# GpSimd scales and rotates the latent queries' rotary parts, in two halves of heads

## The edit

The two calls of `rotate_q` leave DVE. POOL gets a function of the same name: it waits for the squares of its half (`latent_squared`, since the gain is multiplied in place), does the same seven operations on the same tiles, and counts in a new semaphore `q_rotated`. POOL's order becomes: rotation of half 0, root of queries half 0, root of keys half 0, rotation of half 1, root of queries half 1, root of keys half 1. DVE waits for `q_rotated` of 1 before the first staging and of 2 before the staging of pair 2. The rotation of the keys' part uses another corner of `rtmp`.

```diff
@@ DVE @@
-            q4 = qm.rearrange("p a (h n) -> p a h n", n=192)[:, :, :, P:192]
-            gain_q = pe_gain[:, 0:1, :].unsqueeze(1).to_broadcast([P, TT, HD // 2, 64])
-            wide = [rope[:, n, :, :].unsqueeze(2).to_broadcast([P, TT, HD // 2, 32]) for n in range(2)]
-
...
-            def rotate_q(half):
-                heads = slice(4 * half, 4 * half + 4)
-                link(dve.tensor_tensor(q4[:, :, heads, :], q4[:, :, heads, :], gain_q, ALU.mult))
-                rotate(q_pe[:, :, heads, :], q4[:, :, heads, :], rtmp[:, :, heads, :], wide[0], wide[1])
...
-            rotate(k_pe[:, :, :], kpe, rtmp[:, :, 0, :], rope[:, 0, :, :], rope[:, 1, :, :])
+            rotate(k_pe[:, :, :], kpe, rtmp[:, :, HD - 1, :], rope[:, 0, :, :], rope[:, 1, :, :])
             work("g")
             sum_q(0)
-            work("gg")
-            rotate_q(0)
-            work("g")
+            work("ggg")
             pl.step("block", 7)
             sum_k(0)
             work(A2)
...
+            dve.wait_ge(q_rotated, 1)
             stage_mla(0, 0)
             stage_mla(0, 2)
             work("aa")
...
             sum_q(1)
             sum_k(1)
             work("aa")
-            rotate_q(1)
             sums_mla(0)
...
                     dve.wait_ge(norm_given, pl.at("norm", 2))
                     pl.step("norm", 2)
+                    dve.wait_ge(q_rotated, 2)
                     stage_mla(0, 4)
@@ POOL @@
-            for half in range(2):
-                half_root(0, half)
-                half_root(16, half)
+            q4 = qm.rearrange("p a (h n) -> p a h n", n=192)[:, :, :, P:192]
+            gain_q = pe_gain[:, 0:1, :].unsqueeze(1).to_broadcast([P, TT, HD // 2, 64])
+            wide = [rope[:, n, :, :].unsqueeze(2).to_broadcast([P, TT, HD // 2, 32]) for n in range(2)]
+
+            def rotate_q(half):
+
+                pool.wait_ge(latent_squared, 2 * half + 2)
+                heads = slice(4 * half, 4 * half + 4)
+                x, tmp, dst = q4[:, :, heads, :], rtmp[:, :, heads, :], q_pe[:, :, heads, :]
+                pl.link(pool.tensor_tensor(x, x, gain_q, ALU.mult))
+                pool.tensor_tensor(dst[:, :, :, 0:32], x[:, :, :, 0:32], wide[0], ALU.mult)
+                pool.tensor_tensor(dst[:, :, :, 32:64], x[:, :, :, 32:64], wide[0], ALU.mult)
+                pl.link(pool.tensor_tensor(tmp, x[:, :, :, 32:64], wide[1], ALU.mult))
+                pl.link(pool.tensor_tensor(dst[:, :, :, 0:32], dst[:, :, :, 0:32], tmp, ALU.subtract))
+                pl.link(pool.tensor_tensor(tmp, x[:, :, :, 0:32], wide[1], ALU.mult))
+                pool.tensor_tensor(dst[:, :, :, 32:64], dst[:, :, :, 32:64], tmp, ALU.add).then_inc(q_rotated, 1)
+
+            pool.wait_ge(pe_in, 32)
+            rotate_q(0)
+            half_root(0, 0)
+            half_root(16, 0)
+            rotate_q(1)
+            half_root(0, 1)
+            half_root(16, 1)
```

More of the change, by code:

```diff
@@ L353, in build @@
         head_out, head_scaled, head_oT, head_high, head_done = (sem("head_" + n) for n in ("out", "scaled", "oT", "high", "done"))
+        q_rotated = sem("q_rotated")
         latent_copied, latent_squared, pe_ready = sem("latent_copied"), sem("latent_squared"), sem("pe_ready")
```

## What the kernel has to compute

```python
q_m = (rms_norm(cq, g_q_a[l]) @ w_q_b[l]).reshape(b, s, H_MLA, QK_HEAD)          # 8 heads of 128 + 64
kv = (rms_norm(ckv, g_kv_a[l]) @ w_kv_b[l]).reshape(b, s, H_MLA, QK_NOPE + V_MLA)
k_nope, v_m = kv[..., :QK_NOPE], kv[..., QK_NOPE:]
k_m = jnp.concatenate([k_nope, jnp.broadcast_to(k_pe[:, :, None, :], ...)], axis=-1)
q_m = rope_tail(rms_norm(q_m, g_q_mla[l]), cos, sin)
k_m = rope_tail(rms_norm(k_m, g_k_mla[l]), cos, sin)
b_out = latent_attention(q_m, k_m, v_m).reshape(b, s, MLA_WIDTH)
```

## The kernel as it stood

| what | value |
|---|---|
| median of 3 runs | 2230.77 us (2227.85 to 2232.64) |
| the profiled execution's own time | 2234.22 us |
| its span, first to last instruction | 2232.4 us |
| PE busy | 2134.4 us, 96% |
| DVE busy | 1510.5 us, 68% |
| ACT busy | 953.2 us, 43% |
| POOL busy | 164.9 us, 7% |
| mean granted TensorE clock | 0.983 |

### One profiled run, no edit

How to read it: one execution, slowest core, us unless ns; L and a number is a source line. 1 busy time by engine, 2 the same in 40 slices (tenths; PEclk the granted TensorE clock), 3 DMA queues, 4 the chain that set the end, 5 groups by cost and what they waited for, 6 DMA issues and landing times.

```text
span 2232.4 us, 26077 instructions
## 1 busy us (share of the span) xinstructions
PE 2134.4 (96%) x9598; PEld 1700.8 (76%) x9598; DVE 1510.5 (68%) x1659; ACT 953.2 (43%) x1232; POOL 164.9 (7%) x227
## 2 busy tenths in 40 slices
PE   6989997878899999999999999999999999999998
PEld 3448886666788888888888888887887878888887
DVE  4668987877777755555555555489878888865554
ACT  2115446543444444334444454434444444444443
POOL 2000012200000000000000007030202000000000
PEclk9999999899899999999999999999999999999999
DMA  9989981568688866567666566655555555557654
GB/s 341 416 343 328 375 299 44 173 217 332 235 287 280 269 192 187 193 193 213 190 187 190 196 207 208 181 177 168 166 149 167 181 184 168 189 185 245 188 189 151
DMA packets 223263, 490.19 MB, mean 220 GB/s; under 512 B 15322, under 2 KB 17728, under 8 KB 221872
## 3 DMA queue, kind: packets, MB, share of 16 engines
q1 hardware_dynamic: 218080, 467.20, 63.5%
q0 software_dynamic: 4112, 17.16, 2.3%
q10 hardware_dynamic: 960, 4.35, 0.5%
HBM read 482.35 MB, written 6.29 MB: 219 GB/s over the span
## 4 chain that ended last, share of the span: by engine, by line
PE 81%; DVE 8%; DMA 7%; ACT 2%; issue 1%; POOL 0%; DVEq 0%; SPq 0%; ACTq 0%; PEldq 0%; POOLq 0%
PE psum L565 73%; DMA ring<-in_w_ada 5%; DVE w_lo L1850 2%; DVE acc L1872 1%; DMA raw<-in_w_gate 1%; DMA raw<-in_w_out 1%; DVE acc_b L1872 1%; ACT w_hi L1226 1%; PE psum L621 1%; PE psum L947 1%; PE psum L987 1%; PE psum L522 1%; PE psum L755 1%; PE psum L606 0%; PE psum L1196 0%
## 5 line engine op out<-in xcount | busy, mean ns | idle before, releaser
L1850 DVE TENSOR_TENSOR w_lo<-raw,w_hi 128x1024 fp32r<-128x1024 f32 x666 | 819.1, 1237 | 567.0 <-ACT w_hi L1226 556.7
L1226 ACT ACTIVATE w_hi<-raw 128x1024 fp32r<-128x1024 f32 (+1 forms) x666 | 701.3, 1056 | 1000.1 <-PE psum L565 850.6
L565 PE MATMUL psum<-w_hi,x_hi 128*128 128x512 f32 (+1 forms) x1920 | 761.5, 397 | 19.9 <-DVE w_lo L1850 19.8
L565 PE MATMUL psum<-w_lo,x_hi 128*128 128x512 f32 (+1 forms) x1920 | 748.8, 390 | 0.0
L565 PE MATMUL psum<-w_hi,x_lo 128*128 128x512 f32 (+1 forms) x1920 | 747.9, 390 | 0.0
L565 PEld LDWEIGHTS psum<-w_hi,x_hi 128*128 128x128 f32 x1920 | 362.2, 189 | 104.9 <-DVE w_lo L1850 18.4
L565 PEld LDWEIGHTS psum<-w_lo,x_hi 128*128 128x128 f32 x1920 | 362.2, 189 | 76.1
L565 PEld LDWEIGHTS psum<-w_hi,x_lo 128*128 128x128 f32 x1920 | 362.8, 189 | 73.1 <-issue 1.2
L565 PE MATMUL psum<-w_hi,f_hi 128*128 128x512 f32 x352 | 137.7, 391 | 0.0
L565 PE MATMUL psum<-w_lo,f_hi 128*128 128x512 f32 x352 | 137.1, 389 | 0.0
L565 PE MATMUL psum<-w_hi,f_lo 128*128 128x512 f32 x352 | 137.0, 389 | 0.0
(11 more groups left out here) (382 smaller groups left out, 1806.8 us busy)
## 6 DMA issues: line engine op xcount, KB each, us to landing
raw<-in_w_in SPq DMA_DIRECT2D x264, 512.0 KB, 4.3
ring<-in_w_ada SPq DMA_DIRECT2D x132, 512.0 KB, 6.3
raw<-in_w_gate SPq DMA_DIRECT2D x88, 512.0 KB, 3.7
raw<-in_w_up SPq DMA_DIRECT2D x88, 512.0 KB, 3.8
raw<-in_w_down SPq DMA_DIRECT2D x88, 512.0 KB, 3.6
raw<-in_w_out SPq DMA_DIRECT2D x64, 512.0 KB, 4.2
raw<-in_w_ada SPq DMA_DIRECT2D x60, 512.0 KB, 4.7
raw<-in_w_branch SPq DMA_DIRECT2D x48, 512.0 KB, 4.3
```

The lines of the kernel that those rows point to most:

```text
L565: last = pe.matmul(pair(b)[:, a, 0:width], x[:, k, cut], w[:, s, kk, 0:width], start=(u == 0 and kk == 0 and n == 0), stop=(u == units - 1 ...
L1226: act.activation(w_hi[:, s, :, 0:width], raw[:, r, :, 0:width], ACT.Copy).then_inc(hi_ready, 1)
L1850: dve.tensor_tensor(w_lo[:, s, :, 0:width], raw[:, r, :, 0:width], w_hi[:, s, :, 0:width].bitcast(F32), ALU.subtract).then_inc(raw_used, 1)
```

## A guess before measuring

PE bounds the kernel, busy 96% of the span, so the change acts only where PE waits, in latent attention. 0 (half 0) + 4.7 (staging) - 1.2 (off DVE) = +3.5 us: 2234.3 us, range 2229 to 2238.

## Measured

New time over old: 1.0017, so close to no change.

| | before | after |
|---|---|---|
| median of 20 runs | 2231.57 us | 2235.53 us |
| lowest and highest | 2226.93 to 2234.26 us | 2230.67 to 2238.59 us |
| ratio, 95% interval | | 1.0017 (1.0010 to 1.0024) |
| span of the profiled execution | 2232.4 us | 2233.6 us |
| POOL busy | 164.9 us | 180.5 us |

By the ratio the change costs 3.8 us (2.2 to 5.4); the two medians lie 3.96 us apart. The forecast was +3.5 us.

The account below looks back on a forecast made before the run.

Parts of the forecast that it names:

- the likeliest case: Whole kernel: a change within 0.2% (4.5 us), reading as no change, given 0.62.
- Half 0 costs nothing: POOL's first rotation, before the keys' root: costs 0, between 0 and 0.5 us.
- the forecast's worst case: Half 0 on POOL: each of four DVE units "g" costs 1.2 us; queries' root ends at 425.6.
- Half 1 is beside the staging and makes it 4.7 us later: First attention staging: DVE and POOL take turns, so staging ends at 434.9 instead of 430.2; range 1.0 to 5.4 us.
- POOL's work is 5.0 us: Seven rotation operations per half on POOL: 5.0 us from nearest rows, 10 us at the upper end.
- The second rival: POOL's rotation takes longer than the nearest rows, 6.0 us or more a half; +5.5 us, 2236.3 us; chance 0.25.
- 1.2 us come back at pair 1's maximum: Half 1 off DVE: at most 1.2 us gained at pair 1's maximum, then PE's scores bound.
- The clock: Scores of pair 0: longer PE idling keeps its clock low longer; +1.0 us more, 2235.3 us; chance 0.10.
- Its own sign: Profile after: PE's output projection beginning 3 to 4 us later.
- No collision: First staging: POOL loses each turn or operations do not collide; 2229.6 to 2230.6 us; chance 0.15.

Follow-up runs that it names:

- e2: The change with the rotation of half 1 put back on DVE, only half 0 on POOL; ratio to the kernel before 0.9999 (0.9989 to 1.0008).
- e3: The change with the rotation of half 0 put back on DVE, only half 1 on POOL; ratio to the kernel before 1.0019 (1.0010 to 1.0028).
- e4: The kernel before plus seven POOL operations on spare data right behind the keys' root; ratio to the kernel before 1.0023 (1.0013 to 1.0034).
- e1: The change with POOL's rotation of half 1 waiting until both first stagings are counted; ratio to the kernel before 0.9994 (0.9985 to 1.0003).
- e9: The change with POOL's rotation of half 1 waiting for the maxima of pair 0; ratio to the kernel before 1.0016 (1.0006 to 1.0025).
- the old path: Kernels with half 1's rotation on DVE and no POOL reading beside the staging; first output matmul 48.4 to 50.8 us after staging began, mean 49.4.
- e10: The change with half 1's rotation deferred until both first stagings are counted, run again; ratio to the kernel before 0.9996 (0.9985 to 1.0007).
- r3: The kernel before, unchanged, profiled a third time; first output matmul 50.8 us after the staging began.
- e5: The change with 36 and 8 unused matmuls on PE during its waits; ratio to the kernel before 1.0009 (1.0000 to 1.0018).

## Afterwards

### Why the prediction was right

The time was: +3.5 us forecast, +3.8 us (2.2 to 5.4) measured, within 0.2% as the likeliest case had it. The prediction had held so small a difference to be out of reach of a measurement; the interval of twenty runs, 1.0010 to 1.0024, excludes that nothing changed. By its steps:

- *Half 0 costs nothing.* Right (e2). The rotation took longer than its own 5.0 us, as foreseen for turns with the units "g": in the change's POOL timeline below it lasts from 411.33 to 419.14, 7.8 us against at most 10.2 allowed for. POOL then idled 0.64 us ahead of the keys' root; the forecast's worst case had it 0.5 us late.

```profile
411.33 1.29 POOL L2923 TENSOR_TENSOR proj<-proj,pe_gain 128x512 f32<-128x512 f32 x1 [16.00 <-ACT squares L1465]
...
418.41 0.73 POOL L2929 TENSOR_TENSOR q_pe<-q_pe,rtmp 128x256 f32<-128x256 f32 x1
...
422.65 1.16 POOL L2910 TENSOR_SCALAR head_stats<-head_stats 128x8 f32<-128x8 f32 x1 [0.64 <-DVE head_stats L2174]
```

- *Half 1 is beside the staging and makes it 4.7 us later.* The mechanism was right (e3, e4, e1), the size was not: 3.7 us. The term took seven POOL operations, 5.0 us, less 0.05 us each for the overlap of successive instructions. There were six in the way, since one staging operation passed in a link's gap and the last POOL operation came behind the last of DVE. And the overlap was four times as large: the first wait was 1.06 us where POOL's gain takes 1.27 us with nothing in its way, the others 0.52 us where a product takes 0.72 us (e9), each 0.20 or 0.21 us less. 1.27 + 5 x 0.72 - 6 x 0.2 = 3.7.
- *POOL's work is 5.0 us.* Undersized. With nothing in the way it is 1.27 + 6 x 0.72 = 5.6 us (e9). By itself that would have made the staging later than forecast; the two errors of the point above were larger. The second rival wanted 6.0 us or more and did not come. The 1.96 of the Trainium skill, "GPSIMD Engine Reference", section 3.1, is a little nearer than the 1.5 that was read from plainer tiles: 5.6 over 3.2 is 1.75.
- *1.2 us come back at pair 1's maximum.* 1.3 to 1.6 us (change and e4, e1 and e2). What bounds it then was foreseen too: DVE waits for PE's scores, forecast 2 us and measured 1.90 us in the change:

```profile
449.51 0.69 DVE L2197 TENSOR_REDUCE small<-psum 128x2 f32<-128x512 f32 x1 [1.90 <-PE psum L850]
```

- *The clock,* the third rival, priced at +1.0 us and with a chance of 0.10. This is the step that failed, hidden by the 4.7. Its own sign was there: the output projection was to begin 3 to 4 us later, and between the two profiles it begins 2.3 us later, because both are at the low level. The rival was argued on a profile in which the low level was there already, and asked only whether it would last longer. It is the other way: before, the level was low in two of the five profiles with the old path, and the long wait made it low every time. From the high level the change adds 3.7 (staging) + 2.4 (clock) - 1.3 to 1.6 (rotation) = 4.5 to 4.8 us, 53.1 - 48.5 = 4.6 in the profiles. The kernel before is 0.9 us above its high level on the average of the five profiles with the old path (49.4 - 48.5), which leaves 1.5 us of the 2.4 and makes 3.8.
- *No collision,* the first rival, fell with the first two rows of DVE after.

So the forecast landed by luck, by two errors that nearly cancel: the collision a microsecond too large, and the clock, worth 1.5 us on the average, left at nothing.

### What to carry to other kernels

An operation moved to an idle engine is not free where the two engines cannot read SBUF together: look for what the other engine does at that moment, and put the moved work beside reductions (e9) or waits, never behind the signal that releases the critical engine. The engine that gives the signal should not start reading right after it; here one wait (e1) took back the 3.8 us. And a stage with short idle stretches of TensorE can have two clock levels in the same kernel, so profile it more than once before a difference of 2 us is explained.

### What was unexpected of the hardware

- The same idle stretch of PE, 2.8 us, was followed by 2.4 GHz in five profiles and by 1.2 GHz in three, with 2.3 us between the two at the output projection. After 5.3 to 5.5 us it was the low level in four of four. The chip alone does not decide: e9 (high), e10 and r3 (low) ran on one chip. Matmuls without a use in the gap kept the high level in both kernels that had them.
- A float32 matmul of 128x128 stands as two instructions in the profile, 0.12 us each; e5's 36 are x72.
- POOL's root lasted 1.65 us beside DVE's units "a" in the change (423.89), but 2.74 us beside them in e1 (441.14). What decides between the two was not tried. And a small DVE operation with one SBUF input, L2199 in e1, took 0.66 us where it takes 0.17 us in e9, beside POOL's product. Which of its accesses waits was not tried.
- Not tried: the change deferred as in e1 and with PE kept busy. From e1's 46.9 us at the high level an estimate is 2.5 us less than the kernel before (49.4 us on the average of its levels).
